# Forming the next stage's normalised tiles from the new x, in halves

## The diff under test

Before, `hx` of a token tile was formed beside x: (bank times norm weights times output weights) times `rstd`, plus old x times norm weights (`xg`); each bank was therefore read twice by VectorE, and x itself was updated at the end of the turn. After, each bank is read once by VectorE (`y`), x is updated first, in two halves of 1024 columns, and `hx` is the new x times norm weights, also in halves. TensorE's transposes wait for one half at a time. `xg`, the product of the two weight vectors, and the x update at the end of the turn are gone. The old x is now needed ahead of `hx`; its reload is two transfers, one per token tile, and the extra reload ahead of layer 1's mixer output is dropped. In output stages with token sums the sums stand one chunk later.

```diff
-                pool.dma_start(xres[:].rearrange("p m n -> p (m n)"), x_dram).then_inc(x_back, 16)
+                for m in range(MT):
+                    pool.dma_start(xres[:, m, :], x_dram[:, m * D:(m + 1) * D]).then_inc(x_back[m], 16)
...
-                    reload_x("gla_qk", sums_used("gla_r", 1))
...
+            def new_x(m):
+                for half, done in ((slice(0, HALF), x_left), (slice(HALF, D), x_done)):
+                    nc.vector.scalar_tensor_tensor(out=xres[:, m, half], in0=y[:, m, half], scalar=rstd[:, m:m + 1],
+                                                   in1=xres[:, m, half], op0=ALU.mult, op1=ALU.add).then_inc(done, 1)
+            def new_h(m):
+                xs_done[0] += 1
+                for half, ready, done in ((slice(0, HALF), x_left, h_left), (slice(HALF, D), x_done, h_done)):
+                    dve.wait_ge(ready, xs_done[0])
+                    nc.vector.tensor_tensor(hx[:, m, half], xres[:, m, half], pre_gain[:, half], ALU.mult)\
+                        .then_inc(done, 1)
...
                 def free_bank(m, k):
                     b, n, _ = last[m][k]
-                    scaled_y(b, m, n).then_inc(bank_free[b], 1)
+                    then(scaled_y(b, m, n))
+                    dve.sem_inc(bank_free[b], 1)
...
                 post_root(0)
-                then(scaled_h(b, 0, n))
+                free_bank(0, len(last[0]) - 1)
+                for ready in x_ready[0]:
+                    dve.wait_ge(*ready)
                 root_ready()
-                h_update(0)
-                free_bank(0, len(last[0]) - 1)
+                new_x(0)
+                new_h(0)
...
                 post_root(1)
-                for b, n, _ in last[1][early:]:
-                    ins = scaled_h(b, 1, n)
-                then(ins)
+                for k in range(early, len(last[1])):
+                    free_bank(1, k)
                 if known:
                     split(st, 2, (0, 1))
+                for ready in x_ready[1]:
+                    dve.wait_ge(*ready)
                 root_ready()
-                h_update(1)
+                new_x(1)
+                new_h(1)
                 split(st, 3, (0, 1))
-                for k in range(early, len(last[1])):
-                    free_bank(1, k)
                 rest_transposes(nxt, 1)
-                for ready in x_ready:
-                    dve.wait_ge(*ready)
-                x_update(0)
-                xs_done[0] += 2
-                dve.wait_ge(x_done, xs_done[0] - 1)
-                x_update(1)
...
-                rest8(first, first_sums, gains_ready, other_sums)
+                rest8(first, gain_ready, other_sums, first_sums)
...
             def transposes(name, ready_sem, n0, src=hx, left_sem=None):
                 def run(m):
-                    pe.wait_ge(ready_sem, n0 + m + 1)
                     for b in range(4):
+                        if b == 0 and left_sem is not None:
+                            pe.wait_ge(left_sem, n0 - 2 + m + 1)
+                        elif b == 2 or b == 0:
+                            pe.wait_ge(ready_sem, n0 + m + 1)
```

More of the change, by code:

```diff
@@ L120, in build @@
     SPILLS = ["x_out0", "gu0", "gla_qk", "x_out1", "gu1"]
-    RELOADS = ["x_out0", "gu0", "gla_qk", "mix_out1", "x_out1", "gu1"]
+    RELOADS = ["x_out0", "gu0", "mix_out1", "x_out1", "gu1"]
     def kept_count(name):
@@ L276, in build @@
         x_kept = sem("x_kept")
-        x_back = sem("x_back")
+        x_back = [sem(f"x_back{m}") for m in range(MT)]
         hi_done = sem("hi_done")
@@ L308, in build @@
         h_done = sem("h_done")
+        h_left = sem("h_left")
+        x_left = sem("x_left")
         x_done = sem("x_done")
@@ L561, in _ @@
                 turn_roots()
-                pool.wait_ge(h_done, 2 * NORMS.index(f"pre_x{l}") + 2)
+                pool.wait_ge(h_done, 2 * TURNS.index(f"pre_x{l}") + 4)
                 pool.dma_start(kx[:].rearrange("p k t -> p (k t)"), kv_dram[l, 0]).then_inc(kv_in, 16)
@@ L1422, in known_parts, with turn @@
                 then(nc.vector.tensor_scalar(part[:, m:m + 1], ssq[:, m:m + 1], 1.0 / D, EPS, ALU.mult, ALU.add))
-            def turn(st, last, nxt, known=False, summed=False, x_ready=()):
+            def turn(st, last, nxt, known=False, summed=False, x_ready=((), ())):
                 def post_root(m):
@@ L1437, in free_bank @@
                     b, n, _ = last[m][k]
-                    scaled_y(b, m, n).then_inc(bank_free[b], 1)
+                    then(scaled_y(b, m, n))
+                    dve.sem_inc(bank_free[b], 1)
                 def first_bank(m):
                     squared()
-                    b, n, _ = last[m][0]
-                    scaled_h(b, m, n)
                     free_bank(m, 0)
@@ L1454, in turn @@
                     if k < len(last[0]) - 1:
-                        scaled_h(b, 0, n)
                         free_bank(0, k)
                 post_root(0)
-                then(scaled_h(b, 0, n))
+                free_bank(0, len(last[0]) - 1)
+                for ready in x_ready[0]:
+                    dve.wait_ge(*ready)
                 root_ready()
-                h_update(0)
-                free_bank(0, len(last[0]) - 1)
+                new_x(0)
+                new_h(0)
                 if early and not summed:
@@ L1497, in turn, with output @@
                 return late
-            def output(name, st_next, nxt, x_ready, x_again_ready=()):
+            def output(name, st_next, nxt, x_ready):
                 strips = plan[name]["strips"]
@@ L1509, in run @@
                                 dve.wait_ge(w_used, strips[i].c + 4 * q + 4 + W_SLOTS)
-                            scaled_h(2 * q + m, m, 2 * i + q)
                             scaled_y(2 * q + m, m, 2 * i + q).then_inc(y_scaled, 1)
                     return run
[L1514 to L1523, removed]
+                gain_ready(1)
                 if second.g is None:
-                    rest8(first, x_first, x_second)
+                    rest8(first, nothing, gain_ready)
                     lead(second, scale(0, 0), scale(0, 1))
@@ L1531, in output @@
                         known_parts(m)
-                    return turn(st_next, last_quad(second), nxt, True)
+                    return turn(st_next, last_quad(second), nxt, True, x_ready=x_ready)
                 first_sums, other_sums = token_adds(name)
[L1534 to L1539, removed]
                 def scale_right():
@@ L1544, in scale_right @@
                         cols = slice(NB, 2 * NB)
-                        then(nc.vector.tensor_tensor(hx[:, m, cols], y[:, m, cols], pre_gain[:, cols], ALU.mult))
                         nc.vector.tensor_tensor(y[:, m, cols], y[:, m, cols], gain[:, cols], ALU.mult)
-                rest8(first, first_sums, gains_ready, other_sums)
+                rest8(first, gain_ready, other_sums, first_sums)
                 lead(second, scale(0, 0), nothing, lambda: token_lo(name))
@@ L1551, in output @@
                     dve.wait_ge(bank_free[m], second.u + 1)
-                return turn(st_next, last_quad(second), nxt, True, True, x_again_ready)
+                return turn(st_next, last_quad(second), nxt, True, True, x_ready)
             def rest_tiles(name, banks, first_tile, scale=None):
@@ L1805, in _ @@
                 late = output(f"mix_out{l}", strip_of(f"xq{l}"), f"pre_x{l}",
-                              ((x_again, 16) if l == 0 else (x_back, back_count("gla_qk")),),
-                              ((x_back, back_count("mix_out1")),) if l else ())
+                              [((x_again, 16) if l == 0 else (x_back[m], back_count("mix_out1")),)
+                               for m in range(MT)])
                 def score_scales():
@@ L1844, in _ @@
                 rest_tiles(f"x_pv{l}", [k % 4 for k in range(8)], 0)
-                late = output(f"x_out{l}", strip_of(f"gu{l}"), f"pre_ff{l}", (),
-                              ((x_back, back_count(f"x_out{l}")),))
+                late = output(f"x_out{l}", strip_of(f"gu{l}"), f"pre_ff{l}",
+                              [((x_back[m], back_count(f"x_out{l}")),) for m in range(MT)])
                 pl = plan[f"gu{l}"]
@@ L1897, in _ @@
                         gain_ready()
-                        dve.wait_ge(x_back, back_count(f"gu{l}"))
+                        for m in range(MT):
+                            dve.wait_ge(x_back[m], back_count(f"gu{l}"))
                     if more and s == FT - 12:
                         gain_ready(1)
[L1901 to L1906, removed]
                 if more:
@@ L2084, in transpose_quad, with transposes @@
                         ins.then_inc(work_full[b], 1)
-            def transposes(name, ready_sem, n0, src=hx):
+            def transposes(name, ready_sem, n0, src=hx, left_sem=None):
                 pl = plan[name]
                 def run(m):
-                    pe.wait_ge(ready_sem, n0 + m + 1)
                     for b in range(4):
```

(6 more changed lines are left out.)

## The computation

```python
def rmsnorm(x, g):
    xf = x.astype(F32)
    y = xf * lax.rsqrt(jnp.mean(xf * xf, axis=-1, keepdims=True) + EPS)
    return (y * g.astype(F32)).astype(x.dtype)
...
    for layer in range(DEPTH):
        g = norms[layer]
        h = rmsnorm(x, g[0])
        mix = even_mixer(...) if layer % 2 == 0 else odd_mixer(...)
        x = x + rmsnorm(mix, g[1])
        h = rmsnorm(x, g[2])
        x = x + rmsnorm(memory_cross_attention(...), g[3])
        h = rmsnorm(x, g[4])
        x = x + rmsnorm(swiglu(h, ...), g[5])
```

## The kernel as it stood

| | |
|---|---|
| median of three runs | 2847.41 us (2847.11 to 2847.91) |
| the profiled execution | 2846.54 us, span in the trace 2844.8 us |
| TensorE matmul busy | 2826.8 us, 99% of the span, granted clock 0.999 |
| VectorE busy | 2207.7 us, 78% |
| ScalarE busy | 1586.4 us, 56% |
| chain that ended last | TensorE 32%, VectorE 1%, issue 1% (followed back to 1867.7 us) |
| old x times norm weights (L1395) | 10 x 2286 ns on VectorE |
| norm weights times gains (L1399) | 5 x 2286 ns on VectorE |

### Profiler output for the unedited kernel

The page is one execution under the profiler, slowest core; times in us unless marked ns, Lnnn a source line. Parts: engine busy times, 40 slices in busy tenths (PEclk is TensorE's granted clock), DMA queues, the critical chain, the costliest instruction groups (busy, mean ns, idle before and its releaser), DMA issues. The chain is left out here.

```text
span 2844.8 us, 31833 instructions
## 1 busy us (share of the span) xinstructions
PE 2826.8 (99%) x12990; PEld 2346.7 (82%) x12990; DVE 2207.7 (78%) x1517; ACT 1586.4 (56%) x1432; POOL 53.0 (2%) x109
## 2 busy tenths in 40 slices
PE   9999999999999999999999999999999999999998
PEld 7888888888888888888888888778888888888887
DVE  7888787669699988885456877899599888986444
ACT  7666555546356655664444765556456656655443
POOL 0000000000000000000000000000000000000000
PEclk9999999999999999999999999999999999999999
DMA  7674754656466546547555654656566556456552
GB/s 273 230 279 168 275 198 176 244 181 243 177 221 237 184 173 235 214 170 282 192 193 174 214 192 167 237 188 236 205 214 223 183 215 232 170 190 271 195 194 94
DMA packets 240241, 593.01 MB, mean 208 GB/s; under 512 B 9009, under 2 KB 9041, under 8 KB 223585
## 3 DMA queue, kind: packets, MB, share of 16 engines
q1 hardware_dynamic: 233792, 532.72, 52.5%
q0 software_dynamic: 5424, 47.78, 4.3%
q10 hardware_dynamic: 880, 10.49, 0.9%
HBM read 569.98 MB, written 20.97 MB: 208 GB/s over the span
## 5 line engine op out<-in xcount | busy, mean ns | idle before, releaser
L1183 DVE TENSOR_TENSOR w_lo<-wide,w_hi 128x2048 fp32r<-128x2048 f32 x556 | 1261.8, 2290 | 371.4 <-ACT w_hi L604 367.8
L604 ACT ACTIVATE w_hi<-wide 128x2048 fp32r<-128x2048 f32 x556 | 1060.2, 1915 | 478.6 <-PE ps L1934 367.3
L1934 PE MATMUL ps<-w_hi,act_hi 128*128 128x512 f32 x3272 | 877.3, 391 | 0.3 <-ACT w_hi L617 0.2
L1934 PE MATMUL ps<-w_lo,act_hi 128*128 128x512 f32 x3272 | 872.3, 389 | 0.9 <-DVE w_lo L1183 0.9
L1934 PE MATMUL ps<-w_hi,act_lo 128*128 128x512 f32 x3272 | 871.3, 389 | 0.0
L1934 PEld LDWEIGHTS ps<-w_lo,act_hi 128*128 128x128 f32 x3272 | 613.9, 188 | 130.5 <-DVE w_lo L1183 3.1
L1934 PEld LDWEIGHTS ps<-w_hi,act_lo 128*128 128x128 f32 x3272 | 614.4, 188 | 128.1
L1934 PEld LDWEIGHTS ps<-w_hi,act_hi 128*128 128x128 f32 x3272 | 611.9, 188 | 127.9 <-issue 1.9
L1187 DVE TENSOR_TENSOR wide<-wide,wide 128x2048 f32<-128x2048 f32 x114 | 261.1, 2290 | 5.6 <-DVE w_sum L1187 0.5
L1138 ACT ACTIVATE act_hi<-mid 128x256 fp32r<-128x256 f32 x80 | 33.4, 418 | 243.1 <-PE ps L1934 243.1
L604 ACT ACTIVATE w_hi<-w_sum 128x2048 fp32r<-128x2048 f32 x38 | 73.0, 1922 | 102.3 <-DVE w_sum L1187 90.7
(11 more groups left out here) (266 smaller groups left out, 1655.2 us busy)
## 6 DMA issues: line engine op xcount, KB each, us to landing
wide<-in_ffn_w_gate SPq DMA_DIRECT2D x88, 1024.0 KB, 8.4
wide<-in_ffn_w_up SPq DMA_DIRECT2D x88, 1024.0 KB, 7.3
wide<-in_ffn_w_down SPq DMA_DIRECT2D x88, 1024.0 KB, 4.8
wide<-in_odd_w_in SPq DMA_DIRECT2D x48, 1024.0 KB, 5.6
wide<-in_xattn_wk SPq DMA_DIRECT2D x32, 1024.0 KB, 7.8
wide<-in_xattn_wv SPq DMA_DIRECT2D x32, 1024.0 KB, 6.7
wide<-in_even_w_in SPq DMA_DIRECT2D x32, 1024.0 KB, 6.8
wide<-in_xattn_wq SPq DMA_DIRECT2D x32, 1024.0 KB, 5.5
```

Of the source, the lines that this page charges most:

```text
L604: nc.scalar.activation(w_hi[:, c % W_SLOTS, :], src, ACT.Copy).then_inc(hi_done, 2)
L1183: nc.vector.tensor_tensor(w_lo[:, c % W_SLOTS, :], src, w_hi[:, c % W_SLOTS, :].bitcast(F32), ALU.subtract).then_inc(lo_done, 2)
L1934: return nc.tensor.matmul(dst, lhs, rhs, start=start, stop=stop, skip_group_check=loose)
```

## Measured

The edit hardly moved the run time (+0.13%).

The changed kernel took 2850.51 us (median of 20 runs, 2849.36 to 2852.80), the kernel before 2846.63 us beside it (20 runs, 2846.25 to 2847.91): 3.9 us more, a ratio of 1.0013 with a 95% interval of 1.0007 to 1.0019. That is within 0.2%, and clear of noise. The profiled execution of the changed kernel took 2851.34 us, 4.8 us more than that of the kernel before.

The account below looks back on a forecast made before the run. TensorE was taken to bound the kernel (2826.8 of 2844.8 us busy). The terms 3.6 + 0.1 + 1.7 - 1.5 gave +3.9 us, forecast 2851.3 us, within 0.2% of before, range 2847.3 to 2855.5.

Parts of the forecast that it names:

- TensorE bounds the kernel, and the VectorE work between turns can return little: Whole kernel: TensorE busy 2826.8 of 2844.8 us; removing roughly 50 us of VectorE work between turns returns 1.5 us at most.
- The three turns behind stages with token sums cost 1.2 us each: Turns with sums: 0.4 us wait for first act_lo, 0.6 for tile 1's left half, 0.2 for right; 3.6 us in all.
- The slack of 1.1 us: Turns with sums: first act_lo ended near 2132.5, its matmul started at 2133.60; a 1.4 us delay leaves a 0.4 us wait.
- Layer 0's mixer turn has slack enough, 0.1 us: Turn of layer 0's mixer: slack absorbs the longer VectorE sequence, leaving 0.1 us added.
- The turn into layer 1 costs 1.7 us: Turn into layer 1: already waits 0.6 us for hx, so left half's 1.5 us delay shows fully; 1.7 with right half.
- At most 1.5 us come back, from one wait of 0.8 us and three short ones: Between turns: less VectorE work removes the 0.8 us wait and three short waits for lo parts, 1.5 us at most.
- The strongest counter-case: Three turns with sums: reloaded x, needed ahead of hx, lands late, some 2 us each, for 2857 us.

## Looking back

### Why the prediction was right

The forecast was 3.9 us more, and 3.9 us were measured (2850.51 against 2846.63). The cause is VectorE's longer sequence between the root of the output and the next stage's `hx` in four of five turns: with the turn into layer 1 alone in its old form the kernel took 2847.91 us, and that turn added 0.05 us in place of 3.24. The mechanism was forecast; that the total came out so exactly is luck, because two terms of the sum were off, in opposite directions.

- **TensorE bounds the kernel, and the VectorE work between turns can return little.** Right: 55.6 us of VectorE's busy time went and no stage gained but one.
- **The three turns behind stages with token sums cost 1.2 us each.** Right in sum and in place: 1.22, 1.23 and 1.22 us. Two halves of x (2.48 us) and two products (2.35 us) now stand ahead of the first `act_lo`, where one update of 2.35 us and two bank reads stood. The slack of 1.1 us is used up, and tile 1's `hx` comes late by two short waits. The split was off: 0.4 us was forecast for tile 0 and 0.8 for tile 1, and by the starts of TensorE's instructions tile 0 cost 0.66 us and tile 1 some 0.54. That VectorE's sequence sets these waits shows where it was made 0.25 us longer per tile, by ordering the halves left then right: each of these turns then added 1.71 or 1.72 us.
- **Layer 0's mixer turn has slack enough, 0.1 us.** Right: 0.03 us.
- **The turn into layer 1 costs 1.7 us.** Too small: 3.24 us in the trace. The delay of `hx` was 1.88 us and not 1.5, because the three banks that tile 1 scales there now have a stop for completion behind each: with one stop behind the third alone the kernel took 2849.13 us, and TensorE's wait fell from 2.51 to 2.04 us. And behind the 2.51 us of idleness the granted clock fell to half, which the sum had not seen: the 16 transposes took 3.63 us in place of 1.97. Less a pause of 0.27 us that this turn had before and has no longer, this makes up the 1.4 us or so that remain (3.24 less 1.88). In the trace with the one stop, where the clock stayed at 1.00, the turn added 1.37 us, no more than its longer wait (2.04 less 0.63).
- **At most 1.5 us come back, from one wait of 0.8 us and three short ones.** Too small: 2.60 us, all of it in layer 1's mixer output. The sum took each wait as the view of waits lists it, 1.4 us for the three in that stage. By the starts of TensorE's instructions their gaps held 1.94 us, and matmuls that start late behind them the other 0.66 us. With the removed products put back as dead work the stage lost the whole gain (0.47 us added), and the kernel took 2854.19 us, although the dropped reload of x stayed dropped and the sums stayed one chunk later: the gain is VectorE's time, not the reload's.
- **The strongest counter-case was the reloaded x coming late.** It did not: in all three turns behind stages with token sums tile 0's x update was released by the root, 0.21 us after VectorE fell idle, and not by a transfer.

In the profiled execution the terms come to 4.3 us, and 0.45 us at the start, ahead of the change, make up the 4.8 us. So the total was met because a term 1.5 us too small and a return 1.1 us too small nearly cancelled, and because the median of the 20 times falls between two groups. Nine of them lie at 2850.05 us or less, with a median 2.9 us above the kernel before, and nine at 2851.12 or more, with a median 4.7 us above it; 3.9 us belongs to neither. An estimate without the fallen clock (1.37 us and 0.47 for the stops in the turn into layer 1, the other terms as in the trace) gives 2.9 us. That fits a clock that falls in about half of the executions. What stays open is how often it does: each kernel has one trace, and no run shows the clock execution by execution.

### What to carry to other kernels

Before moving work from an engine with slack onto its critical sequence, write down for each place where the bounding engine takes over how long its input was ready: here 1.1 and 1.8 us in one kind of turn and nothing in another, against 55.6 us of saved work that was worth 2.6 us in one stage. Splitting a result in halves helps the consumer only if it is held up by the first half; where it runs into the second one at once, the end of the producer's sequence sets the time. A wait for completion behind each of several independent instructions costs VectorE time that one wait behind the last does not.

### What the runs showed of the hardware that was not expected

- **A wait of 2.5 us can bring TensorE's clock down.** After 2.51 us without work the granted clock was 0.53, near the lower of its two levels (1.2 of 2.4 GHz), and the transposes started every 0.213 us; at 1.00 they start every 0.109 us. In the kernel with the dead work, behind a wait of 2.5 us in the same place, it fell eight transposes later (0.82, then 0.50). With the old form of the turn, behind a wait of 0.65 us, and with one stop behind the three products, behind 2.04 us, it stayed at 1.00, in one execution each; behind two waits of 1.42 and 1.36 us, with eight transposes between, it fell. The Trainium skill ("TensorE: Matmul & The Clock Gate", Part 1) says that a gate sets the clock to 1.2 or 2.4 GHz by how busy the engine has been lately; the traces agree with the two levels.
- **A stop for completion costs VectorE about 0.24 us between independent 128 x 512 products.** They start 0.60 us apart without it (1.88 us for three of 0.68 us) and 0.84 us apart with it (2.36 us for three). The Trainium skill ("VectorE: DVE Perf Modes", The DRAIN you can't avoid) tells of a measurement in which a semaphore behind each instruction cost nothing. The traces agree: three products that raise a semaphore each took 1.88 us, and so did three in the kernel before with none behind the first two. What costs is that VectorE waits for it: taking two such waits away gave back 0.47 us of the sequence and as much of TensorE's wait.
